# A decoder-layer step on one core: token rows transposed on VectorE, GpSimd's scaling moved, paced key gathers, and search counts between key copies

## The chip, the cores and the metric

The kernel runs on one core of one Trainium2 chip. The time is the device time of one launch in microseconds (us). The core has five engines with queues of their own: TensorE (PE; PEld is its weight load), VectorE (DVE), ScalarE (ACT), GpSimd (POOL) and SyncE (SP), which here only issues DMAs. They meet only at semaphores.

## The reference

The program is one layer of a hybrid decoder, for 2048 prompt tokens and 32 sample tokens (8 sequences of 4, each with 4096 past keys in pages of 128), width 1024, float32.

```python
xn = rmsnorm(h, norm1_w)                    # x * lax.rsqrt(mean(x*x) + EPS) * w, by token
q, k, v, q_idx, k_idx, w_idx, z, xbc, dt_raw = project(xn, w_in)      # one product, columns split
s = einsum('bthd,bsd->bths', q_idx, k_idx) * (IDX_DIM ** -0.5)        # indexer: 4 heads of 64
score = einsum('bths,bth->bts', relu(s), w_idx) * (IDX_HEADS ** -0.5)
_, idx = lax.top_k(score, topk)                                      # the 256 best keys of each query
y = bias + sum(xp[:, j:j + T] * w[j] for j in range(4))              # causal convolution of xbc, silu
```

Attention over the chosen keys, a Mamba-2 scan of the convolved columns, an output projection and a mixture of experts follow; the change doesn't touch them.

## The kernel before

`trunk_step` (L3237) runs the stages one after another, with a barrier of all engines between two: project, ssd_prompt (the scan), ssd_sample, score_sample, attend_prompt, attend_sample, mix_out, experts, combine.

**project** takes the prompt in four groups (NG) of four tiles (GROUP) of 128 tokens, then the 32 sample tokens. The whole of w_in stays in SBUF (w, eight slices of 128 rows). For each group:

- SyncE loads x, one DMA a tile (L313 for group 0, L343 after), tokens in partitions. ScalarE squares each tile with a running sum (`squares`, L653), DVE makes means (L446), GpSimd raises them to -0.5 (L398) and multiplies each tile by its tokens' values (L401), TensorE transposes it in eight 128x128 pieces into two PSUM banks (`turn`, L760), and DVE copies these out with a multiplication by norm1_w (`turned_out`, L452) into xT, which has the channels in partitions. TensorE does this for group g+1 only after all products of group g, since there is one xT.
- TensorE then runs 14 chunks (`chunk`, L779: 16 matmuls of 512 tokens, some 7 us; in the order CHUNKS) for the columns that are wanted channel-major. ScalarE evacuates each (`evac`, L677). The last six are the convolution's: DVE does numbers 0, 2 and 4 (L459 to L469), GpSimd 1, 3 and 5 (L408 to L418), ScalarE the silu (L682). They go out through two buffers, so a convolution waits for the store of the one two before.
- Token-major columns follow, tile by tile: rw (L800; DVE copies it out in `row_out`, L477 to L481) and z (L805; ScalarE copies it, `z_copy`, L688, through two PSUM banks, so TensorE's z of tile 2 waits for the copy of tile 0).
- TensorE computes index scores of the group before beside the chunks (L793), ScalarE and DVE weigh them (L697, L500).

**The search.** The 256th best score of each query is found bit by bit, 31 bits for each of four tiles: for each bit DVE forms a candidate (L524), counts the scores above it for its two tiles (L504), ScalarE does two others with Sign and a sum (L703), and DVE takes or drops the bit (L529, L532). Group g works on the scores of group g-1; the tables BESIDE and ROWS say how many steps stand beside each chunk and each token-major tile (in group 2: two beside each of the last ten chunks, and 4, 4, 3, 0 in the tiles). All of these stand in the engines' order as written, so a late instruction holds what is behind it. Then DVE makes the masks (`masks`, L538 to L562, `drop_mask`, L1763 to L1771) and SyncE stores them; SyncE's order has the mask stores of the group before, then the x loads, then the qT stores from the staging buffers of ScalarE's first evacuations. Group 3's scores are searched on through ssd_prompt, ssd_sample and score_sample (LATE = 24).

At the start TensorE also makes eight rows of the relative-position bias (L812) for the `skew` stores, six of them after the transposes. At the end `turn`, `turned_out` and the rest are done once more for the sample tokens, then their products (L861) and DVE's and ScalarE's copies (L613 to L621, L739, L741).

**ssd_sample** has GpSimd gather indexer keys of the past by indirect DMA (L1334), four for each sequence (MG), 256 KB each, for five sequences (FIRST_KEYS), and then take a power (L1336) for the norm of the stage's output, which DVE applies (L1447) and SyncE stores (L1325). **score_sample** gathers the other three sequences' (L1553). In its loop over the eight sequences TensorE transposes the keys (L1686), ScalarE copies them out of PSUM in four pieces (`copies`, L1569), TensorE makes the scores SB (L1702), ScalarE takes their Relu into sw (L1578), and TensorE sums over heads into X (L1713). After the Relu of the first four sequences ScalarE does the two counts of one step of the prompt's search (L1561) for DVE (L1613 to L1624); behind the last step DVE makes the last four masks.

## Time and profile before

| | |
|---|---|
| runs | 3378.36, 3387.21, 3387.21 us (median 3387.21) |
| profiled execution | 3389.14 us, span 3387.3 |
| granted TensorE clock, mean | 0.908 |
| busy share, PE / DVE / ACT / POOL | 82% / 48% / 31% / 24% |
| project | 5 to 791 us; first product 38.88; groups 1, 2, 3 begin at 201.03, 370.42, 558.45 |
| PE busy in group 0 and group 1 | 160.16 of 162.1 us, 164.51 of 169.4 us |
| ssd_prompt, ssd_sample | 791 to 965, 965 to 1003.6 us |
| score_sample | 1003.6 to 1097.9 us (94.3) |
| its key copies of sequences 1 to 5 start at | 1011.63, 1022.42, 1030.42, 1040.05, 1049.62 |

The span runs from the first to the last instruction of the profiled execution, and the times in all rows count from its start. A row of the timeline is one instruction, or several of one kind in a run (x4), with what it waited for in brackets: [0.85 <-DVE pj_xT L452] says that the engine was idle for 0.85 us before it and that DVE's line 452 released it. A q behind an engine's name is its queue or sequencer. Rows by form give a group's busy time, the mean of one in ns, and the idle time ahead.

### The profile page before, as it was taken

The numbers are of one execution on the slowest core, as the hardware profiler recorded it, in microseconds if no ns is written. First come the engines' busy times: TensorE is split into PE (matmuls) and PEld (weight loads), VectorE is DVE, ScalarE is ACT, GpSimd is POOL, SyncE is SP. The second block draws the span as 40 slices with busy tenths as digits, with TensorE's granted clock in tenths as the row PEclk, the third lists the DMA queues.
The fourth block names the chain that finished last, engine by engine and source line by source line (L and its number), as shares of the span: only waits on it lengthen the run. The fifth ranks groups of instructions, "written<-read, shape, count | busy, mean of one in ns | idle before, by whom it ended". The sixth has DMA issues, their size and how long they took to land. (4 is left out here: it accounts for less than half of the span.)

```text
span 3387.3 us, 43104 instructions
## 1 busy us (share of the span) xinstructions
PE 2793.7 (82%) x14178; PEld 1358.1 (40%) x14179; DVE 1616.9 (48%) x3740; ACT 1040.6 (31%) x1887; POOL 813.5 (24%) x940
## 2 busy tenths in 40 slices
PE   7999997986965666786776769996999999999960
PEld 3545454353542334454554544443333333333320
DVE  1136477686866678887663333445111111111117
ACT  1123263563334569874453320010000000000002
POOL 1404031123550323223232410000111111111126
PEclk9999999997867868998997889997999999999985
DMA  5010101012341111100002856542788668886758
GB/s 206 29 48 27 58 16 44 22 39 61 107 130 50 55 29 33 36 29 11 13 13 59 274 162 194 168 153 65 272 298 292 244 226 298 302 288 245 268 189 333
DMA packets 239488, 456.08 MB, mean 135 GB/s; under 512 B 39212, under 2 KB 92958, under 8 KB 239342
## 3 DMA queue, kind: packets, MB, share of 16 engines
q1 hardware_dynamic: 195838, 334.50, 28.8%
q0 software_dynamic: 27872, 89.48, 8.5%
q10 hardware_dynamic: 15632, 30.29, 2.4%
q8 instruction: 75, 1.23, 0.2%
q14 instruction: 71, 0.58, 0.1%
HBM read 368.53 MB, written 85.65 MB: 134 GB/s over the span
## 5 line engine op out<-in xcount | busy, mean ns | idle before, releaser
L779 PE MATMUL pj_cm<-pj_xT,pj_w 128*64 128x512 f32 (+1 forms) x1216 | 397.7, 602 | 5.7 <-ACT pj_xst L677 3.2
L3039 DVE TENSOR_TENSOR ex_hid<-ex_sg,ex_pgu 128x256 f32<-128x256 f32 x83 | 35.0, 421 | 586.3 <-ACT ex_sg L2999 586.3
L3068 PE MATMUL ex_pgu<-pre_down_wgu,ex_xT 128*64 128x512 f32 x1312 | 293.5, 600 | 13.4 <-DVE ex_xT L3035 13.4
L3068 PE MATMUL ex_pgu<-ex_wgu,ex_xT 128*64 128x512 f32 x1344 | 297.7, 595 | 0.0
L2221 PE MATMUL ap_SB<-keep_kT,ap_qs 64*128 64x512 f32 (+3 forms) x640 | 173.3, 634 | 110.9 <-DVE ap_m L2153 80.4
L779 PEld LDWEIGHTS pj_cm<-pj_xT,pj_w 128*64 128x64 f32 (+1 forms) x1216 | 154.3, 164 | 241.7 <-issue 232.1
L2232 PE MATMUL ap_TB<-keep_const,ap_L 128*128 128x128 f32 x1088 | 173.9, 302 | 70.4 <-ACT ap_PT L2014 48.7
L2002 ACT ACTIVATE ap_L<-ap_L,ap_nm 128x128 f32<-128x128 f32 (+15 forms) x128 | 153.2, 1197 | 198.1 <-DVE ap_nm L2158 187.4
L2232 PEld LDWEIGHTS ap_TB<-keep_const,ap_L 128*128 128x128 f32 x1088 | 128.1, 151 | 151.7 <-ACT ap_L L2002 62.3
L2991 POOL DMA_INDIRECT ex_xg<-xn,ex_cur x168 | 161.0, 958 | 104.2 <-issue 104.2
L703 ACT ACTIVATE se_U<-se_sc,se_cand 128x512 bf16<-128x512 f32 (+4 forms) x141 | 162.1, 1151 | 59.8 <-DVEq L525 59.7
L2014 ACT ACTIVATE ap_PT<-ap_TB 128x512 f32<-128x512 f32 (+3 forms) x320 | 155.6, 529 | 72.9 <-PE ap_TB L2232 71.3
L2241 PE MATMUL ap_OB<-ap_PT,keep_V 128*64 128x128 f32 x2176 | 153.9, 302 | 21.0 <-ACT ap_PT L2014 21.0
L504 DVE TENSOR_SCALAR_CACHE_REDUCE se_U<-se_sc,se_cand 128x384 bf16<-128x384 f32 (+7 forms) x162 | 165.0, 1050 | 12.6
L3003 ACT ACTIVATE ex_hT<-ex_ph 128x256 f32<-128x256 f32 x83 | 31.8, 383 | 441.2 <-issue 440.2
L3068 PEld LDWEIGHTS ex_pgu<-pre_down_wgu,ex_xT 128*64 128x64 f32 x1312 | 91.2, 138 | 186.6 <-issue 172.8
L2988 POOL COPY ex_cur<-pre_rows 128x2 int32 x84 | 15.4, 183 | 617.8 <-DVE ex_xT L3035 617.7
L3068 PEld LDWEIGHTS ex_pgu<-ex_wgu,ex_xT 128*64 128x64 f32 x1344 | 92.8, 137 | 174.9 <-issue 174.9
L2241 PEld LDWEIGHTS ap_OB<-ap_PT,keep_V 128*64 128x64 f32 x2176 | 136.8, 153 | 59.9 <-ACT ap_PT L2014 41.8
L2999 ACT ACTIVATE ex_sg<-ex_pgu 128x256 f32<-128x256 f32 x83 | 31.8, 383 | 403.4 <-PE ex_pgu L3068 403.4
L3084 PE MATMUL ex_py<-ex_wd,ex_hT 128*64 128x512 f32 x672 | 151.4, 592 | 2.3 <-ACT ex_hT L3003 2.3
L3084 PE MATMUL ex_py<-pre_down_wd,ex_hT 128*64 128x512 f32 x656 | 147.7, 592 | 0.0
(552 smaller groups left out, 4631.4 us busy)
## 6 DMA issues: line engine op xcount, KB each, us to landing
pre_down_wgu<-in_w_gate SPq DMA_DIRECT2D x16, 2048.0 KB, 9.4
pre_down_wgu<-in_w_up SPq DMA_DIRECT2D x16, 2048.0 KB, 15.1
pre_down_wd<-in_w_down SPq DMA_DIRECT2D x16, 2048.0 KB, 9.6
ex_wgu<-in_w_gate SPq DMA_DIRECT2D x16, 2048.0 KB, 8.9
ex_wgu<-in_w_up SPq DMA_DIRECT2D x16, 2048.0 KB, 14.7
ex_wd<-in_w_down SPq DMA_DIRECT2D x16, 2048.0 KB, 9.7
yslot<-ex_y ACTq DMA_DIRECT2D x166, 128.0 KB, 6.5
pj_x<-in_x_prompt SPq DMA_DIRECT2D x16, 512.0 KB, 5.3
```

The lines of the kernel that those rows point to most:

```text
L504: v.tensor_scalar(hits[s][:, 0:keys(h, s)], row_of(h, s), cand[:, s:s + 1].bitcast(F32), None, op, ALU.add, accum_out=cnt[:, s:s + 1])
L703: act_e.activation(hits[s][:, 0:keys(h, s)], row_of(h, s), ACT.Sign, bias=cand[:, s:s + 1].bitcast(F32), scale=-1.0, accum_out=cnt[:, s:s ...
L779: mm = pe.matmul(cm[u % 2][cols * n:cols * n + cols, 0:width_], w[:, k, c0:c0 + cols], xT[:, k, 0:width_], start=(k == 0), stop=(k == KD - 1))
L2002: s_.activation(L[:, u % 2, e, 0:n], L[:, u % 2, e, 0:n], ACT.Exp, bias=nm[:, h:h + 1], accum_out=rs[:, i % 2, h:h + 1]).then_inc(exp_ok, 1)
L2014: s_.activation(PT[:, e, o:o + w], TB[t % 2][:, 0:w], ACT.Copy).then_inc(pt_ok, 1)
L2221: pe.matmul(SB[:, 2 * (use % 2) + e, 0:w], qs[hs, i % 2, c, :], keep["kT"][hs, o:o + w], start=True, stop=True).then_inc(s_ok, 1)
L2232: mm = pe.transpose(TB[t % 2][:, j:j + P], L[:, u % 2, e, o + j:o + j + P], ident)
L2241: mm = pe.matmul(OB[HD * e:HD * e + HD, P * c:P * c + P], keep["V"][:, kb, HD * e:HD * e + HD], PT[:, e, P * kb:P * kb + P], start=(kb == ...
L2991: pool.indirect_dma_start(xg[:, hh, :], None, quarters, bass.IndirectOffsetOnAxis(ap=cur[:, hh:hh + 1], axis=0)).then_inc(sm["xg_in"], 16)
L3039: v.tensor_tensor(hid[:], sg[:], pgu[:, DE // 2:DE], ALU.mult).then_inc(sm["hid_ok"], 1)
L3068: mm = pe.matmul(pgu[BR * t:BR * t + BR, :], xT[:, k, :, :], wgu[par][:, k, :, 256 * t:256 * t + 256], start=(k == 0), stop=(k == KD - 1))
L3084: mm = pe.matmul(py[BR * t:BR * t + BR, :], hT[:, k % 2, k // 2, :], wd[par][:, k, 512 * t:512 * t + 512], start=(k == 0), stop=(k == 3))
```

## The change

- x is loaded with four DMAs a tile, each a quarter of the columns into 32 partitions: partition 32q+i has columns 256q to 256q+255 of tokens i, 32+i, 64+i and 96+i. norm1_w is loaded as four broadcasts, and the rows of w_in are taken in the order that fits (`w_rows`). The sums of squares are made by quarters (16 pieces of 128x256 on ScalarE a group), beside chunk 4 instead of after the convolutions, and added over the four partitions of a token by one matmul with the constant same_row (`sums`), which DVE's means (position 9) read.
- GpSimd raises 16 columns instead of 4 and scales with two tensor_tensor a tile, by the token's value and by norm1_w, ahead of its convolution 5 instead of after it. For group 0 DVE does the scaling.
- The transposes on TensorE and their copies are gone; DVE transposes 32x32 blocks of a whole tile with one instruction (`turn`), in the loop of `row_out`, after the tile's z, for the next group. The sample tokens go the same way within group 3.
- The skew stores go behind the first qT stores, six of the bias rows between the halves of the first three chunks.
- The gathers wait so that no more than two are outstanding (`gather_keys`, with two semaphores for each sequence).
- In score_sample the two counts of a search step stand before the third and the fourth key copy of the next sequence instead of after the Relu.

```diff
+            def load_rows(s, src):
+                groups = src.shape[0] // 32
+                for q in range(4):
+                    sp.dma_start(x[32 * q:32 * q + 32, s, 0:256 * groups].rearrange("p (h c) -> p h c", h=groups),
+                                 src[:, 256 * q:256 * q + 256].rearrange("(h i) c -> i h c", i=32)).then_inc(x_in[s], 16)
             for s in range(GROUP):
-                sp.dma_start(x[:, s, :], xp[0, s * P:(s + 1) * P, :]).then_inc(x_in[s], 16)
+                load_rows(s, xp[0, s * P:(s + 1) * P, :])
...
+            for q in range(4):
+                sp.dma_start(n1[32 * q:32 * q + 32, :], io["norm1_w"][0:1, 256 * q:256 * q + 256].to_broadcast([32, D // 4])).then_inc(par_in, 16)
+            w_rows = io["w_in"][0].rearrange("(q k j) c -> k q j c", q=4, j=32)
...
-            sp.wait_ge(vec_cp, HEADS)
-            for h in range(HEADS):
-                sp.dma_start(io["skew"][h].rearrange("(q c) -> q c", c=384), vec[:, h, :]).then_inc(skew_w, 16)
...
+                if g == 0:
+                    sp.wait_ge(vec_cp, HEADS)
+                    for h in range(HEADS):
+                        sp.dma_start(io["skew"][h].rearrange("(q c) -> q c", c=384), vec[:, h, :]).then_inc(skew_w, 16)
...
-            def normalise(g, parts, subs):
+            def powers(g, cols):
                 pool.wait_ge(mean, g + 1)
-                pool.tensor_tensor(rstd[0:parts, :], ms[0:parts, :], half[0:parts, :], ALU.pow).then_inc(powd, 1)
+                pool.tensor_tensor(rstd[:, 0:cols], ms[:, 0:cols], half[:, 0:cols], ALU.pow).then_inc(powd, 1)
                 pool.wait_ge(powd, g + 2)
+            def normalise(g, subs, groups):
+                powers(g, 4 * (subs - 1) + groups)
+                each = [P, groups, D // 4]
                 for s in range(subs):
-                    pool.tensor_scalar(x[0:parts, s, :], x[0:parts, s, :], rstd[0:parts, s:s + 1], None, ALU.mult).then_inc(normed, 1)
+                    here = x[:, s, 0:256 * groups].rearrange("p (h c) -> p h c", h=groups)
+                    pool.tensor_tensor(here, here, bc(rstd[:, 4 * s:4 * s + groups].unsqueeze(2), each), ALU.mult)
+                    pool.drain()
+                    pool.tensor_tensor(here, here, bc(n1[:].unsqueeze(1), each), ALU.mult).then_inc(normed, 1)
...
-            normalise(0, P, GROUP)
+            powers(0, 4 * GROUP)
+            pool.wait_ge(par_in, 16 * 6)
             pool.wait_ge(bits_in, 16 * 6)
             for g in range(NG):
                 for m in range(1, CT, 2):
+                    if m == CT - 1:
+                        normalise(g + 1, GROUP if g + 1 < NG else 1, 4 if g + 1 < NG else 1)
                     conv(g, m)
-                if g + 1 < NG:
-                    normalise(g + 1, P, GROUP)
-            normalise(NG, DEC, 1)
...
-            def means(g, parts, n):
-                v.wait_ge(sq, n)
-                v.tensor_scalar(ms[0:parts, :], ssq[0:parts, :], 1.0 / D, EPS, ALU.mult, ALU.add).then_inc(mean, 1)
-            def turned_out(g, parts, subs):
-                for s in range(subs):
-                    for hf in range(2):
-                        v.wait_ge(turned, 2 * (g * GROUP + s) + hf + 1)
-                        v.tensor_tensor(xT[:, 4 * hf:4 * hf + 4, s * P:s * P + parts],
-                                        tp[hf][:].rearrange("p (k t) -> p k t", t=P)[:, :, 0:parts],
-                                        bc(n1[:, 4 * hf:4 * hf + 4].unsqueeze(2), [P, 4, parts]), ALU.mult).then_inc(xt_ready, 1)
+            def means(g, cols):
+                v.wait_ge(summed, g + 1)
+                v.tensor_scalar(ms[:, 0:cols], tp[0][:, 0:cols], 1.0 / D, EPS, ALU.mult, ALU.add).then_inc(mean, 1)
+            def turn(g, s, groups):
+                if g:
+                    v.wait_ge(normed, 1 + (g - 1) * GROUP + s + 1)
+                    v.wait_ge(z_done, (g - 1) * GROUP + s + 1)
+                v.transpose(xT[:, :, s * P:s * P + 32 * groups].rearrange("p k (h i) -> p h k i", i=32),
+                            x[:, s, 0:256 * groups].rearrange("p (h k j) -> p h k j", h=groups, j=32)).then_inc(turned, 1)
...
-            means(0, P, GROUP)
-            turned_out(0, P, GROUP)
+            means(0, 4 * GROUP)
+            v.wait_ge(powd, 2)
+            for s in range(GROUP):
+                for h in range(4):
+                    here = x[:, s, 256 * h:256 * h + 256]
+                    v.scalar_tensor_tensor(here, here, rstd[:, 4 * s + h:4 * s + h + 1], n1[:], ALU.mult, ALU.mult)
+                v.drain()
+                turn(0, s, 4)
...
+                    if m == 9:
+                        means(g + 1, 4 * GROUP if g + 1 < NG else 1)
...
-                if g + 1 < NG:
-                    means(g + 1, P, (g + 2) * GROUP)
                 for s in range(GROUP):
                     row_out(g * GROUP + s, s, P)
+                    if s and g + 1 < NG:
+                        turn(g + 1, s - 1, 4)
+                    if s == 2 and g + 1 == NG:
+                        turn(NG, 0, 1)
                     if g:
                         steps(h, *steps_rows(g, s))
+                if g + 1 < NG:
+                    turn(g + 1, GROUP - 1, 4)
...
-            means(NG, DEC, NG * GROUP + 1)
             last = sum(BESIDE[NG - 1]) + sum(ROWS[NG - 1])
-            steps(NG - 2, last, last + 2)
-            turned_out(NG, DEC, 1)
-            steps(NG - 2, last + 2, last + 4)
+            steps(NG - 2, last, last + 4)
...
-            def squares(g, parts, subs):
+            def squares(g, subs, groups):
                 for s in range(subs):
                     act_e.drain()
-                    act_e.wait_ge(x_in[s], 16 * g + 16)
-                    act_e.activation(junk[0:parts, :], x[0:parts, s, :], ACT.Square, accum_out=ssq[0:parts, s:s + 1]).then_inc(sq, 1)
+                    act_e.wait_ge(x_in[s], 64 * g + 64)
+                    for h in range(groups):
+                        part = slice(256 * h, 256 * h + 256)
+                        act_e.activation(junk[:, part], x[:, s, part], ACT.Square, accum_out=ssq[:, 4 * s + h:4 * s + h + 1]).then_inc(sq, 1)
...
+                    if m == 4:
+                        squares(g + 1, GROUP if g + 1 < NG else 1, 4 if g + 1 < NG else 1)
...
-            def turn(n, s, parts):
-                pe.wait_ge(normed, n + 2)
-                for hf in range(2):
-                    pe.wait_ge(xt_ready, 2 * n + hf + 1)
-                    for k in range(4):
-                        mm = pe.transpose(tp[hf][:, k * P:k * P + parts], x[0:parts, s, (4 * hf + k) * P:(4 * hf + k + 1) * P],
-                                          ident[0:parts, 0:parts])
-                    mm.then_inc(turned, 1)
+            def sums(g, cols):
+                pe.wait_ge(sq, 4 * GROUP * g + cols)
+                if g:
+                    pe.wait_ge(mean, g)
+                pe.matmul(tp[0][:, 0:cols], keep["same_row"], ssq[:, 0:cols], start=True, stop=True).then_inc(summed, 1)
+            def bias_rows(h):
+                if h >= 2:
+                    pe.wait_ge(vec_cp, h - 1)
+                pe.matmul(zp[h % 2][:, 0:384], rbb[:, h, :], keep["bucket_prompt"][0:BUCKETS, :], start=True, stop=True).then_inc(vec_ok, 1)
...
+            sums(0, 4 * GROUP)
             pe.wait_ge(rb_ok, 1)
-            for h in range(HEADS):
-                if h >= 2:
-                    pe.wait_ge(vec_cp, h - 1)
-                pe.matmul(zp[h % 2][:, 0:384], rbb[:, h, :], keep["bucket_prompt"][0:BUCKETS, :], start=True, stop=True).then_inc(vec_ok, 1)
-                if h == 1:
-                    for s in range(GROUP):
-                        turn(s, s, P)
+            bias_rows(0)
+            bias_rows(1)
             for g in range(NG):
-                if g:
-                    for s in range(GROUP):
-                        turn(g * GROUP + s, s, P)
-                pe.wait_ge(xt_ready, (g + 1) * (2 * GROUP) + FREE)
+                pe.wait_ge(turned, (g + 1) * GROUP)
...
+                    if m == 8:
+                        sums(g + 1, 4 * GROUP if g + 1 < NG else 1)
                     chunk(g, CHUNKS[m], GW, 0, KD // 2)
+                    if g == 0 and m < 3:
+                        bias_rows(2 * m + 2)
                     for s, kc in blocks[0:1]:
                         index_products(g - 1, s, kc)
                     chunk(g, CHUNKS[m], GW, KD // 2, KD)
+                    if g == 0 and m < 3:
+                        bias_rows(2 * m + 3)
...
+def gather_keys(pool, kid, view, idx, kid_in, b0, b1):
+    for b in range(b0, b1):
+        for m in range(MG):
+            if m >= 2:
+                pool.wait_ge(kid_in[b][m % 2], 16 * (m // 2))
+            elif b > b0:
+                pool.wait_ge(kid_in[b - 1][m], 16 * MG // 2)
+            pool.indirect_dma_start(kid[:, b, m, :], None, view, bass.IndirectOffsetOnAxis(ap=idx[:, b, m:m + 1], axis=0)).then_inc(kid_in[b][m % 2], 16)
...
-            def steps(k0, k1):
-                for k in range(k0, k1):
-                    s.wait_ge(sm["cand_ok"], k + 1 - K0)
-                    for i in range(MINE, GROUP):
-                        s.activation(hits[i][:, 0:keys(i)], row_of(i), ACT.Sign, bias=cand[:, i:i + 1].bitcast(F32), scale=-1.0, accum_out=cnt[:, i:i + 1])
-                    s.drain().then_inc(sm["acnt_ok"], 1)
-            def copies(b):
+            def counts(k):
+                s.wait_ge(sm["cand_ok"], k + 1 - K0)
+                for i in range(MINE, GROUP):
+                    s.activation(hits[i][:, 0:keys(i)], row_of(i), ACT.Sign, bias=cand[:, i:i + 1].bitcast(F32), scale=-1.0, accum_out=cnt[:, i:i + 1])
+                    if i + 1 < GROUP:
+                        yield
+                s.drain().then_inc(sm["acnt_ok"], 1)
+                yield
+            def copies(b, between):
                 for m in range(MG):
+                    if m in (2, 3):
+                        next(between, None)
...
-            copies(0)
+            copies(0, iter(()))
             for b in range(B):
+                between = counts(K0 + b) if b < BITS - LATE - K0 else iter(())
                 if b + 1 < B:
-                    copies(b + 1)
+                    copies(b + 1, between)
                 s.wait_ge(sm["s_ok"], b + 1)
                 if b >= 2:
                     s.wait_ge(sm["st"], b - 1)
                 s.activation(sw[:, b % 2, :].rearrange("p (q j k) -> p k j q", j=4, k=2), SB[:].rearrange("p k (j q) -> p k j q", j=4), ACT.Relu).then_inc(sm["r_ok"], 1)
-                if b < BITS - LATE - K0:
-                    steps(K0 + b, K0 + b + 1)
```

## Rows read from the trace of the kernel before

**Rows 1.** Windows of groups 2 and 3: start:end, length, busy time by engine, clock, DMA, GB/s

```profile
370.40:558.40 188.00, 174.98 (x656) 88.34 (x656) 126.51 (x320) 101.63 (x188) 42.87 (x32) 0.96 0.09 32
558.40:791.00 232.60, 196.61 (x797) 93.51 (x797) 176.45 (x344) 113.87 (x177) 33.24 (x28) 0.92 0.09 30
```

**Rows 2.** Timeline of the opening: start us, length us, engine, line, operation, [idle before]

```profile
5.58 1.76 SPq L313 DMA_DIRECT2D pj_x<-in_x_prompt  x4
...
16.32 11.32 POOL L401 TENSOR_SCALAR pj_x<-pj_x,pj_rstd 128x1024 f32<-128x1024 f32 x4
...
30.91 8.04 PE L812 MATMUL pj_zp<-keep_const,se_sc 32*128 32x384 f32 x12 [1.25 <-DVE se_U L575]
```

**Rows 3.** Timeline of TensorE at the joints into group 1 and group 3

```profile
187.59 7.11 PE L805 MATMUL pj_zp<-pj_w,pj_xT 128*128 128x512 f32 x16
...
201.03 1.51 PE L779 MATMUL pj_cm<-pj_xT,pj_w 128*64 128x512 f32 x6 [0.85 <-DVE pj_xT L452]
...
551.80 5.86 PE L760 MATMUL pj_tp<-keep_const,pj_x 128*128 128x128 f32 x24 [8.02 <-DVE pj_xT L452]
```

**Rows 4.** Timelines of ScalarE, TensorE and GpSimd late in groups 1 and 2

```profile
328.17 0.58 ACT L688 ACTIVATE pj_zst<-pj_zp 128x512 f32<-128x512 f32 x1
...
343.09 2.39 PE L805 MATMUL pj_zp<-pj_w,pj_xT 128*128 128x512 f32 x5
...
433.14 0.60 ACT L677 ACTIVATE pj_xst<-pj_cm 128x512 f32<-128x512 f32 x1 [1.17 <-PE pj_cm L779]
...
486.25 1.28 POOL L418 TENSOR_TENSOR pj_act<-pj_act,pj_tap 128x512 f32<-128x512 f32 x1
...
495.99 0.79 POOL L414 TENSOR_SCALAR pj_act<-pj_xst,pj_cw 128x512 f32<-128x512 f32 x1 [2.63 <-DMA xactT<-pj_act]
...
505.39 1.27 POOL L418 TENSOR_TENSOR pj_act<-pj_act,pj_tap 128x512 f32<-128x512 f32 x1
...
512.15 0.58 ACT L688 ACTIVATE pj_zst<-pj_zp 128x512 f32<-128x512 f32 x1
```

**Rows 5.** Groups of GpSimd by form: busy us, mean ns, idle before

```profile
L418 POOL TENSOR_TENSOR pj_act<-pj_act,pj_tap 128x512 f32<-128x512 f32 x36 | 46.5, 1291 | 5.6 <-issue 0.4
L990 POOL TENSOR_TENSOR sp_tridA<-keep_const,keep_dA 128x1024 f32<-128x1024 f32 x17 | 34.5, 2028 | 58.0 <-PE sp_seg L1196 46.6 <-DVEq L1102 11.5
L995 POOL TENSOR_TENSOR sp_rstd<-sp_ms,sp_half 128x2 f32<-128x2 f32 x16 | 11.2, 698 | 27.9 <-DVE sp_ms L1128 27.8
L398 POOL TENSOR_TENSOR pj_rstd<-pj_ms,pj_half 128x4 f32<-128x4 f32 x4 | 4.1, 1036 | 32.2 <-DVE pj_ms L446 32.2
```

**Rows 6.** Groups of DVE and ScalarE by form, of shapes like those added

```profile
L2793 DVE STREAM_TRANSPOSE mo_xnT<-mo_xq 128x1024 f32<-128x1024 f32 x16 | 19.3, 1208 | 0.1
L500 DVE SCALAR_TENSOR_TENSOR se_sc<-se_U,keep_widx,se_sc 128x256 f32<-128x256 f32 x12 | 5.8, 485 | 4.8 <-ACT se_U L697 3.9
L1055 ACT ACTIVATE sp_junk<-sp_y 128x256 f32<-128x256 f32 x32 | 13.3, 417 | 56.8 <-DVE sp_y L1165 55.2 <-issue 0.4
```

**Rows 7.** Timeline of the end of project

```profile
767.23 1.06 PE L760 MATMUL pj_tp<-keep_const,pj_x 32*128 32x32 f32 x8 [12.62 <-POOL pj_x L401]
...
771.57 12.75 PE L861 MATMUL pj_rw<-pj_w,pj_xT 128*32 128x512 f32 x112 [3.28 <-DVE pj_xT L452]
...
779.33 0.23 DVE L532 SCALAR_TENSOR_TENSOR se_ub<-se_took,se_bits_i,se_ub 128x4 int32<-128x4 int32 x1
```

**Rows 8.** The gathers of ssd_sample: durations and landings of line 1334, then its timeline's end

```profile
L1334 POOL DMA_INDIRECT kid_kid<-in_cache_kidx,keep_idx x20: 942/946/3197, 970.7 to 997.4; - x20
...
DMA to landing us min/median/max: 3.3/3.6/5.6
...
998.36 0.74 POOL L1336 TENSOR_TENSOR sd_rstd<-sd_ms,keep_half 32x2 f32<-32x2 f32 x1
999.13 0.87 DVE L1447 SCALAR_TENSOR_TENSOR smp_yo<-sd_y,sd_rstd,sd_normw 32x256 f32<-32x256 f32 x2 [1.81 <-POOL sd_rstd L1336]
```

**Rows 9.** Timelines of ScalarE and DVE in score_sample, fourth turn of its loop

```profile
1035.94 1.57 ACT L1561 ACTIVATE se_U<-se_sc,se_cand 128x1536 bf16<-128x1536 f32 x1
...
1040.05 1.09 ACT L1569 ACTIVATE ss_KI<-ss_TB 128x512 f32<-128x512 f32 x2 [2.45 <-PE ss_TB L1686]
...
1047.30 0.16 DVE L1622 TENSOR_TENSOR se_took<-se_cnt,se_lim 128x4 int32<-128x4 f32 x1 [5.85 <-ACTq L1562]
```

More of the change, by code:

```diff
@@ L851, in _ @@
             mm.then_inc(st_turned, 1)
-            turn(n, 0, DEC)
-            pe.wait_ge(xt_ready, 2 * n + 2 + FREE)
+            pe.wait_ge(turned, n + 1)
             pe.wait_ge(rw_free, FREE + n)
@@ L1680, in turn @@
             def turn(b):
-                pe.wait_ge(kid_in[b], 16 * MG)
+                for i in range(2):
+                    pe.wait_ge(kid_in[b][i], 16 * MG // 2)
                 for m in range(MG):
@@ L3256, in trunk_step @@
         keep["raw_in"], keep["smp_st"] = a.sem("raw_in"), a.sem("smp_st")
-        keep["kid_in"] = [a.sem(f"kid_in{b}") for b in range(DEC_B)]
+        keep["kid_in"] = [[a.sem(f"kid_in{b}{i}") for i in range(2)] for b in range(DEC_B)]
         keep["const_n"] = 16
```

46 lines of the change are left out of this document (18 added, 28 removed).

## The prediction

> **What bounds the kernel now.** I read first the windows of the stages, cut where the work of a group begins [rows 1]. TensorE is busy 175.0 of 188.0 us in group 2 and 196.6 of 232.6 in group 3 (97% in group 1, the table of stages): in project TensorE sets the pace where no search runs beside it, and from group 2 on something else takes a growing share. A stage ends in a barrier of all engines, so what it gains or loses moves everything behind it one for one, and nothing after score_sample is edited. I then read the timeline at the joints. The opening loads x in four DMAs, squares, scales on GpSimd, then transposes [rows 2]. At the joint of groups 0 and 1 TensorE's z, started at 187.59, ends near 194.5 after its 7.11 us; transposes follow, and the products come back at 201.03, and at the joint before group 3 it waits another 8.0 us, for DVE, which was held by the search [rows 3]. In group 2 ScalarE waits only 1.17 us before an evacuation, and its copy of z (512.15) opens the eleven search steps of the row part, after which group 3 can start; in group 1 that copy stands at 328.17 while TensorE needs it by 343.09 [rows 4]. Near the end of project TensorE waits 12.6 us for the sample tile's scaling, and the search ends at 779.3 [rows 7]. In ssd_sample DVE waits for GpSimd's power, which is queued behind 20 gathers [rows 8]; in score_sample DVE waits for ScalarE's counts, and its masks are what ends last [rows 9].
>
> All sums are against the profiled execution, 3389.14 us (span 3387.3); the median of the runs shown is 1.9 us below it.
>
> **Opening of project.** x comes in 16 DMAs. Four take 1.76 us to issue, so 16 take 7.0 and the last is out at 12.6 [rows 2]; with some 5 us to land, squares (0.42 each, rows 6, four a tile) end near 17.8. The sum over rows on TensorE and the means take it to 18.9. The power over 16 columns: 1.036 us for 4 and 0.698 for 2 [rows 5] give 0.17 a column, so 3.0 us and 22. DVE then does 16 scalings of 128x256 and 4 transposes of 128x1024: 0.485 and 1.208 us [rows 6] (0.41 in a run), so 11.8 us. TensorE starts near 34.1 where it started at 38.9: **-4.8**. The six bias rows that filled 8.04 us before the start [rows 2] move between the chunks: 16 matmuls of 512 columns take 7.11 us [rows 3], so two of 384 take 0.67, six pairs 4.0 (at most 8.0 if they keep their old pace), and the sums 0.3: **+4.3**. The w DMAs are issued 6 us later; the first quarter still lands before 34.
>
> **Joints into groups 1 and 2.** 32 transposes and their 8 evacuations go: 6.5 us up to 201.03 [rows 3]. What is late next is DVE's last transpose: the last row part, 0.9 us after TensorE's last rw (which z follows for 7.11), then 1.2. It waits also for the last z (its tile's z reads xT), so 1.2 + 0.4 stay: **-4.9**, twice. TensorE's sums and the waits add 0.4. Group 2 begins 10 us early.
>
> **What is moved on GpSimd.** Normalising goes ahead of conv 5. It was four operations, 11.3 us, behind all convs. It becomes a power (3.0) and eight tensor_tensor of 128x1024. That form with such operands isn't shown; below it lie two of 128x512 at 1.27 [rows 4] or 128x1024 at its best, 1.9 (mean 2.028) [rows 5], above 2.84, L401's time for one. I take 2.25 with a drain, so 4.6 a tile, 18.4 in all, 21.4 with the power; the bounds are 18 and 26. Conv 5, silu 5 and with it the copy of z(0) come that much later. In group 1 the copy, 328.17 before, moves by +21.4, less the 4.9 us of squares that no longer stand ahead of it (four of ScalarE at 1.23) and less GpSimd's wait for a store ahead of conv 5, some 2.7 us (2.63 in group 2, rows 4): to 342.0, where TensorE needs it at 343.1. So groups 0 and 1 lose nothing, by 2 and 1.2 us.
>
> In group 2 it does not fit. Conv 3 ends at 487.5; +3.0 +18.4 = 509.0; conv 5 takes 10.7 (495.99 to 506.66 [rows 4]): 519.8. ScalarE's 16 squares now stand in the middle of the group: 16 x 0.42 and 4 drains, 7.4 us, where it has 1 us of slack a chunk and 4.7 in all until then, so TensorE stalls 2.2 us. The copy of z(0) comes at 523 instead of 512.15. From it the eleven steps of 3.37 us, the last row part and the transposes take 43 us, no transposes on TensorE behind them: group 3 would start at 566 where it started at 558.45: **+7.5**. Bounds: 0 if GpSimd is at its lower end and the search catches up, +12 at its upper. Net of the 10 us: group 3 starts 2.5 us early.
>
> **Group 3 and end.** Its sample loads are 3 DMAs more ahead of the qT stores, for which ScalarE waited 22 us behind the mask stores: 3 x 0.44 = +1.3; sums and squares +0.6: **+1.9**. At the end the sample tile is turned long before; TensorE's 12.6 us wait [rows 7] goes, and what is late next is the search, that ended at 779.3 and is freed of the square and the two evacuations in its way (1.2 us). DVE's and ScalarE's copies of the sample rows follow it directly instead of waiting for TensorE, whose 12.8 us of sample products began only after that wait: **-4.0** (0 to -5).
> Project: -4.8 + 4.3 - 9.8 + 0.4 + 7.5 + 1.9 - 4.0 = **-4.5**, say -5; range -12 to +4.
>
> **Gathers two at a time.** 20 gathers were issued every 1.25 us (0.946 and 0.30) and landed 3.6 us after their start, 3.3 at the least, 5.6 at the most [rows 8]. Each now waits for the one two before: 1.85 us each. 19 x 1.85 + 0.95 from 970.7 is 1006; the power behind them began at 998.36 and DVE waited 1.81 us for it [rows 8]. The chain power, DVE, store, barrier moves with it; the stores of the state that ended beside it cover 2 us: **+5.5** (+2 at 3.3 us with cover, +11 at 4.4 and more). The 12 of score_sample are needed 40 us later and cost nothing.
>
> The Trainium skill ("DMA: Bandwidth & Descriptors", Anatomy of one DMA) fits such a transfer as 2.0 us plus bytes/436e3, 2.6 us for these 256 KB; the landings of this trace are 1 us above it. By that figure the pace would be 1.3 us and the edit +0.6.
>
> **Counts between key copies.** A step's two Sign counts (1.44 and 1.57 us with reads, 3.0) stood behind the Relu, beside TensorE's X, SB and transposes, with ScalarE idle 2.45 us before the next copies [rows 9]. Now they stand before copies 2 and 3, and the Relu, for which TensorE waits, comes 3.0 us later in each of four turns. A turn of 8.0 to 9.6 us (the starts of the copies, in the table of stages) becomes 11 to 12.6. The four results come at -2.4 (the first count is earlier), +0.7, +3.7 and +6.6 against before. DVE took the last at 1047.30 after 5.85 us of waiting [rows 9], so threshold and masks move with it: **+6.6** (+4 to +9). TensorE's loop ends 12 us later, near 1092, still ahead of the last mask at 1100.
>
> **Sum:** 3389.1 - 5 + 5.5 + 6.6 = 3396.2; less 1.9 for the median, **3394.3**.
>
> **Rivals.**
> *GpSimd too slow (slower).* Its tensor_tensor reads two SBUF operands and ranged from 1.9 to 2.56 us; at 2.56, 24 us of normalising eat the margins of 2 and 1.2 us: +2, +2.9 and +4.1 in groups 0, 1 and 2, so 3403. It decides from 2.35 us an operation. For it: the spread behind the mean 2.028; against it: conv's adds are steady at 1.29 [rows 5].
> The Trainium skill ("GPSIMD Engine Reference", Specifications) has GpSimd share its SBUF interfaces with VectorE where that reads two SBUF inputs; the steady adds beside a busy search speak against much of that here.
> *The sample stages hide it.* The landings are quicker with two in flight, the count is overlapped by TensorE's clock or data waits: those two terms together cost 1 us or less: 3383. For it: landings were measured with up to three in flight; against it: DVE's waits in [rows 9] leave no room.
> *Joints without a price.* In group 2 the copy of z is no later, because squares fit into ScalarE's waits and normalising runs at 1.9 us: project -17 to -20, sample stages +12: 3379 to 3382. If the sample stages are cheaper too, 3370.
> *It doesn't do it.* TensorE still waits at the joints because DVE reaches its last transpose late in every group; it saves 2 instead of 4.9: 3400.
>
> **How the numbers follow.** The forecast 0.46 (3387 to 3402), GpSimd 0.17, hidden 0.15, without a price 0.12, joints 0.10. A measurement can't tell 0.3% (10 us: 3377 to 3397) from no change. Faster: most of the last part of "without a price", a third of "hidden", some of the forecast's low tail, 0.19. Slower: all but a little of GpSimd and joints, a tenth of the forecast's high side: 0.31. Same 0.50. Range 3376 to 3407: below and above lie 1 in 10 each.
>
> **What would show it.** TensorE's first product near 34; joints of 1.5 us; group 2 starting near 360 and group 3 near 556; ScalarE's first z copy of group 2 near 513 in the new time; GpSimd's eight operations at 2.25; gathers at a pitch of 1.85, the power 7 us after where it was in its stage; copies every 11 us in score_sample. It is wrong if group 3 starts before 551 or after 562, or if score_sample is not longer than 94.3 us.

## The result and the profile after

The changed kernel takes 3479.37 us (median of 8), the kernel before 3382.22 us (median of 8): ratio 1.0286, 95% interval 1.0271 to 1.0302. It is slower by some 97 us; 3394.3 us was forecast, with a range up to 3407. The profiled execution of the changed kernel has a span of 3474.5 us, 87.2 more than that of before. Most of the 10 us between the two differences lies in the kernel before: its profiled execution took 3389.14 us, 6.9 above the median of its eight runs (the forecast had subtracted 1.9).

The table is made from the starts of the stages' first rows and of TensorE's first product of each group, in both traces (us; score_sample is counted from GpSimd's first gather in it, at 1004.2 in the kernel before):

| stretch | before | after | difference | forecast |
|---|---|---|---|---|
| start to first product | 38.9 | 40.4 | +1.5 | -4.8 |
| group 0, with the joint behind it | 162.2 | 220.4 | +58.2 | -0.6 |
| group 1, with its joint | 169.4 | 177.0 | +7.6 | -4.5 |
| group 2, with its joint | 188.0 | 195.1 | +7.1 | +7.5 |
| group 3 and end of project | 233.6 | 229.1 | -4.6 | -2.1 |
| ssd_prompt | 173.4 | 171.2 | -2.2 | 0 |
| ssd_sample | 38.8 | 49.2 | +10.5 | +5.5 |
| score_sample | 93.6 | 101.0 | +7.4 | +6.6 |

So 60 of the 87 us lie before group 1, and 1.6 behind score_sample. Timeline of SyncE's queue in the changed kernel (start, length, what is issued):

```profile
5.64 7.47 SPq L318 DMA_DIRECT2D pj_x<-in_x_prompt  x16
...
15.94 13.13 SPq L329 DMA_DIRECT2D pj_w<-in_w_in  x8
29.11 22.72 SPq L331 DMA_DIRECT2D pj_w<-in_w_in  x8
51.88 12.13 SPq L333 DMA_DIRECT2D pj_cw<-in_conv_w  x4
...
65.22 25.15 SPq L337 DMA_DIRECT2D pj_w<-in_w_in  x8
90.42 33.26 SPq L318 DMA_DIRECT2D pj_x<-in_x_prompt  x16
123.72 8.79 SPq L358 DMA_DIRECT2D qT<-pj_stage  x4
```

The x loads, which I had watched, take 7.5 us, near the 7.0 of the forecast (4 took 1.76, [rows 2]). The 24 loads of w_in, as many and as large as before, take 61 us to issue instead of 13. Behind them stand the loads of x for group 1 and the stores of qT, and ScalarE's third evacuation waits for its staging buffer until such a store has landed. From TensorE's timeline and the windows of the same kernel (last three columns: clock, DMA share, GB/s):

```profile
131.55 2.90 PE L807 MATMUL pj_cm<-pj_xT,pj_w 128*128 128x512 f32 x3 [55.30 <-ACT pj_stage L704]
...
66.00:76.00 10.00, 10.00 (x46) 3.08 (x42) 0.56 (x1) 0.00 (x0) 0.18 (x1) 1.00 0.25 91
76.00:86.00 10.00, 0.25 (x2) 0.00 (x0) 0.00 (x0) 0.00 (x0) 0.00 (x0) 0.65 0.25 105
```

The share is the reading that gives it away: 0.25 of the DMA engines, at 91 to 105 GB/s, for most of 75 us, with SyncE held up all the while. The bytes are those of before, so three idle quarters of the engines beside a full queue point to how the transfers are laid out. In the kernel before the same bytes come like this:

```profile
16.00:26.00 10.00, 7.07 (x26) 4.81 (x24) 2.77 (x4) 0.00 (x0) 9.90 (x5) 1.00 1.02 336
36.00:46.00 10.00, 10.00 (x31) 3.25 (x32) 1.75 (x4) 0.00 (x0) 0.00 (x0) 1.00 1.01 383
```

**Group 1.** The joint is 1.4 us where it was 6.3 (the last row below, where [rows 3] had transposes), as forecast, yet the group is 7.6 us longer. TensorE's waits in the changed kernel, from which the other large one behind the first product can be read:

```profile
PE pj_cm L807 <- ACT pj_stage L704: 55.3, 1, 55.3
...
PE pj_rw L828 <- DVE keep_dtr L498: 15.2, 1, 15.2
...
PE pj_cm L807 <- DVE pj_xT L470: 2.8, 2, 1.4
```

The same wait for keep_dtr was 2.92 us before. DVE comes to its copies of rw behind the masks, and these are stretched while GpSimd scales. GpSimd and DVE in the changed kernel, in order of time:

```profile
370.48 5.81 DVE L486 SCALAR_TENSOR_TENSOR pj_act<-pj_xst,pj_cw,pj_act 128x512 f32<-128x512 f32 x3
370.99 1.99 POOL L417 TENSOR_TENSOR pj_x<-pj_x,pj_rstd 128x1024 f32<-128x1024 f32 x1
...
382.52 2.35 POOL L419 TENSOR_TENSOR pj_x<-pj_x,pj_n 128x1024 f32<-128x1024 f32 x1
382.70 2.19 DVE L572 TENSOR_TENSOR se_ub<-se_hi,se_lo 128x1 int32<-128x1 int32 x1
...
384.83 1.89 POOL L417 TENSOR_TENSOR pj_x<-pj_x,pj_rstd 128x1024 f32<-128x1024 f32 x1
384.96 1.78 DVE L574 TENSOR_TENSOR se_cand<-se_ub,se_xb 128x1 int32<-128x1 int32 x1
```

And the same two DVE instructions in the kernel before:

```profile
316.69 0.55 DVE L555 TENSOR_TENSOR se_ub<-se_hi,se_lo 128x1 int32<-128x1 int32 x1
317.32 0.16 DVE L557 TENSOR_TENSOR se_cand<-se_ub,se_xb 128x1 int32<-128x1 int32 x1
```

An instruction on one element a partition takes 2.19 us: it starts 0.18 us after GpSimd's 382.52 and ends at 384.89, with GpSimd's at 384.87. The next takes 1.78 us and ends (386.74) with the next of GpSimd (386.72). That looks like a wait for the other engine's whole instruction, not like slow work. The larger ones fit: of the three in the first row, which take 0.75 us each where nothing holds them, the second ends 0.55 us after GpSimd's 372.98, and the third 0.55 us after its next end, 375.74. GpSimd's power just before, also with two inputs but of 16 columns (367.98 to 370.91), held none: DVE's rows beside it have their usual lengths. Convolution 4 and masks took 310.5 to 333.3 (22.8 us) before and 370.5 to 405.6 (35.1 us) here.

**ssd_sample.** GpSimd's and DVE's rows at its end, against [rows 8], where DVE waited 1.81 us:

```profile
1076.61 0.94 POOL L1303 DMA_INDIRECT kid_kid<-in_cache_kidx,keep_idx  x1 [1.10 <-DMA kid_kid<-in_cache_kidx,keep_idx]
1077.59 0.74 POOL L1371 TENSOR_TENSOR sd_rstd<-sd_ms,keep_half 32x2 f32<-32x2 f32 x1
...
1078.36 0.87 DVE L1482 SCALAR_TENSOR_TENSOR smp_yo<-sd_y,sd_rstd,sd_normw 32x256 f32<-32x256 f32 x2 [12.87 <-POOL sd_rstd L1371]
```

**score_sample.** DVE's last wait for ScalarE's counts, against the 5.85 us of [rows 9]:

```profile
1132.46 0.16 DVE L1659 TENSOR_TENSOR se_took<-se_cnt,se_lim 128x4 int32<-128x4 f32 x1 [9.68 <-ACTq L1597]
```

### The profile page after: what moved, and what is told of

Read it like the earlier page. It is cut to its first block and busy times, and to the rows that moved or that the text cites. A ratio compares the mean times of both kernels' runs of the same rounds, so it can differ in the third digit from the quotient of the medians.

```text
span 3474.5 us, 43028 instructions
## 1 busy us (share of the span) xinstructions
PE 2773.3 (80%) x14052; PEld 1339.5 (39%) x14053; DVE 1637.1 (47%) x3739; ACT 1050.2 (30%) x1983; POOL 826.7 (24%) x949
## 5 line engine op out<-in xcount | busy, mean ns | idle before, releaser
L807 PE MATMUL pj_cm<-pj_xT,pj_w 128*64 128x512 f32 (+1 forms) x1216 | 405.7, 611 | 94.1 <-ACT pj_stage L704 55.3
L730 ACT ACTIVATE se_U<-se_sc,se_cand 128x512 bf16<-128x512 f32 (+4 forms) x141 | 162.2, 1151 | 67.4 <-DVEq L542 66.9
```

Of the source, the lines that this page charges most:

```text
L730: act_e.activation(hits[s][:, 0:keys(h, s)], row_of(h, s), ACT.Sign, bias=cand[:, s:s + 1].bitcast(F32), scale=-1.0, accum_out=cnt[:, s:s ...
L807: mm = pe.matmul(cm[u % 2][cols * n:cols * n + cols, 0:width_], w[:, k, c0:c0 + cols], xT[:, k, 0:width_], start=(k == 0), stop=(k == KD - 1))
```

## The experiments

Lengths are from one profiled execution each unless a ratio is given; how far they repeat is at the end.

**The loads alone, in the kernel before.**

```diff
+            w_rows = io["w_in"][0].rearrange("(q k j) c -> k q j c", q=4, j=32)
-                sp.dma_start(w[:, k, 0:512], io["w_in"][0, k * P:(k + 1) * P, 0:512]).then_inc(w_q, 16)
+                sp.dma_start(w[:, k, 0:512], w_rows[k][:, :, 0:512]).then_inc(w_q, 16)
```

(and so for the other two parts.)

> The kernel before with one part of the change: its 24 loads of w_in take the rows in the changed order (outermost dimension 4); x and its transposes stay, so the products are those of mismatched rows, and only project's times up to group 1 are read. Theory A: issuing them takes 60 us instead of 13, the x, qT and skew transfers behind them on SyncE are late, group 1 starts near 260 instead of 201.03. Theory C (the 64 loads of x with 1 KB runs, or the skew stores' new place, hold SyncE's queue): group 1 starts within 10 us of 201.

```profile
PE pj_cm L780 <- ACT pj_stage L678: 56.8, 1, 56.8
...
16.00:26.00 10.00, 7.07 (x26) 4.81 (x25) 2.79 (x5) 0.00 (x0) 9.90 (x5) 1.00 0.26 100
```

Group 1 started at 259.76 (260.76 in the changed kernel, 201.03 before), TensorE waited 56.83 us for the staging buffer, and the rate was 98 to 105 GB/s while w_in came alone. This one edit brings 58.7 of the 59.7 us. x in 64 pieces and the moved skew stores are cleared.

Its total, 3388.98 us in one run, must not be read against this. At attend_prompt it was still 55.2 us behind the kernel before, but experts took 879 us instead of 920: with products of mismatched rows as its input that stage went through 80 tiles of tokens and not 84.

**The same rows by quarters.**

```diff
-            w_rows = io["w_in"][0].rearrange("(q k j) c -> k q j c", q=4, j=32)
-            for k in range(KD):
-                sp.dma_start(w[:, k, 0:512], w_rows[k][:, :, 0:512]).then_inc(w_q, 16)
+            w_rows = io["w_in"][0].rearrange("(q k j) c -> q j k c", q=4, j=32)
+            for q in range(4):
+                sp.dma_start(w[32 * q:32 * q + 32, :, 0:512], w_rows[q][:, :, 0:512]).then_inc(w_q, 16)
```

> The changed kernel, with w_in loaded by quarters: 12 DMAs of 32 partitions each (the partition is the outermost dimension of 32) instead of 24 of 128 partitions whose outermost dimension is 4. The runs of bytes in memory are the same. Theory A (a DMA is spread over the 16 DMA engines by its outermost dimension, so 4 gives a quarter of the bandwidth: 100 GB/s and a DMA share of 0.25 were seen): w_in arrives at 300 GB/s or more, the first product stands near 34 us, group 1 starts near 200 instead of 260.7, and the time falls by 60 us, to about 3418. Theory B (the jumps between rows or the short runs of bytes make it slow): the bandwidth stays near 100 GB/s and the time within 10 us of 3479.

3428.47 us, ratio to before 1.0143 (1.0115 to 1.0172): 51 us back, where 60 were expected. First product 34.84 (34.1 was forecast), group 1 at 210.95. All DMA engines were busy, but the rate was some half of the 336 to 417 GB/s that 128 rows reach:

```profile
16.00:26.00 10.00, 3.43 (x6) 1.66 (x6) 3.77 (x8) 2.42 (x12) 2.92 (x1) 1.00 1.04 201
26.00:36.00 10.00, 1.17 (x4) 0.53 (x6) 9.46 (x18) 0.00 (x0) 0.00 (x0) 1.00 1.05 208
```

Theory A gave the direction, and missed this: 201 GB/s at a share of 1.04, not 300.

**Quarters in smaller pieces, and from two queues.** The first cuts each load in two by k, alternating quarters; the second has `act_e.dma_start` issue quarters 2 and 3 behind `squares(0, GROUP, 4)`.

> As e1_w_quarters, where all 16 DMA engines were busy and yet moved only 205 GB/s. Here each load is cut in two by k and the quarters alternate, 8 DMAs for each part of w_in. Theory J (a DMA into 32 partitions is limited by what those partitions take in, and the engines work on one DMA at a time): still 205 GB/s, since the engines keep step, and group 1 within 2 us of 210.95. Theory K (DMAs to different quarters overlap when they are short): 250 GB/s or more, and group 1 near 203.

> As e1_w_quarters, with quarters 2 and 3 of w_in issued by ScalarE behind its first squares, so two queues write to different quarters of the partitions at a time (TensorE waits for the last part two chunks earlier). Theory J: the rate rises from 205 towards 350 to 400 GB/s and group 1 starts near 200. If the limit is in the reading of 32 separate rows, it stays near 205 and group 1 within 3 us of 210.95.

206 to 219 GB/s and group 1 at 208.5; 199 to 255 GB/s and group 1 at 207.7 (both without the window of the small conv_w loads, 149 and 158 GB/s). Neither came near 350: that one load goes after another does not explain the low rate of loads into 32 partitions. What does stays open.

**Evenly spaced rows.**

```diff
-            w_rows = io["w_in"][0].rearrange("(q k j) c -> k q j c", q=4, j=32)
+            w_rows = io["w_in"][0].rearrange("(p k) c -> k p c", k=KD)
...
-                            x[:, s, 0:256 * groups].rearrange("p (h k j) -> p h k j", h=groups, j=32)).then_inc(turned, 1)
+                            x[:, s, 0:256 * groups].rearrange("p (h j k) -> p h k j", h=groups, j=32)).then_inc(turned, 1)
```

> The changed kernel with another order of w_in's rows: partition p of slice k holds channel 8p+k instead of 256q+32k+j, so the 24 loads have 128 evenly spaced rows (outermost dimension 128), and DVE's transpose reads its columns with a step of 8. x is loaded as in the change. Theory A (the outermost dimension of 4 limits the load): the rate is 300 GB/s and more as before, the first product near 34, no wait of 55 us for the qT store, group 1 starts near 196 to 200 and the time is about 3410: what is left is the 20 us that sample stages and the masks of group 1 cost. If the jumps between rows were the cause, the rate stays at 100 to 200 GB/s and group 1 above 208. The transpose keeps its 1.24 us if the step costs nothing.

3416.48 us, ratio 1.0095 (1.0075 to 1.0115). The windows of this kernel:

```profile
16.00:26.00 10.00, 3.43 (x6) 1.67 (x6) 3.74 (x8) 2.47 (x12) 2.91 (x1) 1.00 1.01 325
36.00:46.00 10.00, 8.09 (x28) 2.49 (x30) 3.32 (x4) 0.00 (x0) 0.00 (x0) 1.00 1.02 417
```

In these two windows share and rate are those of before, with rows that also lie apart in memory. Jumps between rows are out as the cause. Group 1 started at 202.1, not at 196 to 200: the transpose with a step of 8 took 2.01 us instead of 1.24, so the first product stood at 37.9. For the same reason group 2 took 198.2 us, 3.1 more than with quarters.

**GpSimd's scaling: its place.**

```diff
                 for m in range(1, CT, 2):
-                    if m == CT - 1:
-                        normalise(g + 1, GROUP if g + 1 < NG else 1, 4 if g + 1 < NG else 1)
                     conv(g, m)
+                normalise(g + 1, GROUP if g + 1 < NG else 1, 4 if g + 1 < NG else 1)
```

> As e1_w_quarters, with GpSimd's scaling behind its convolution 5, where it stood before. Theory D (in groups 1 and 2 DVE's instructions with two SBUF inputs wait for GpSimd's 128x1024 tensor_tensor, which lies beside the masks of group 1): the masks and the last convolution of group 1 are no longer stretched, TensorE's wait for keep_dtr falls from 15.2 us to about 3, but the scaling now meets the transposes, which DVE must wait for: group 1 takes 165 to 172 us instead of 177, and group 2 is longer or shorter by less than 5. Theory E (the late silu 5 and z copy cost it): the same gain in group 2 as well, 7 us each.

A miss for both. Group 1 took 178.3 us (177.6 with the scaling ahead) and the wait for keep_dtr was 14.9: moved back, the scaling met the masks' larger instructions instead of the small ones.

```profile
338.19 3.01 DVE L1802 TENSOR_TENSOR_SCAN se_U<-se_U,se_zero 128x384 f32<-128x384 f32 x1
341.27 2.03 DVE L1804 SCALAR_TENSOR_TENSOR se_U<-se_U,se_need 128x384 f32<-128x384 f32 x1
343.37 2.54 DVE L1806 SCALAR_TENSOR_TENSOR se_sc<-se_sc,se_low,se_U 128x384 f32<-128x384 f32 x1
```

The second and third took 0.62 us each in the kernel before. Nor does it take two inputs on DVE. The last step of this mask reads one, and took 0.36 us before:

```profile
345.99 1.89 DVE L1808 TENSOR_SCALAR se_sc<-se_sc 128x384 f32<-128x384 f32 x1
```

So the price follows the overlap, wherever it is put. Group 2 was 2.1 us shorter than with the scaling ahead.

**GpSimd's scaling: its form.**

```diff
-                    pool.tensor_tensor(here, here, bc(rstd[:, 4 * s:4 * s + groups].unsqueeze(2), each), ALU.mult)
-                    pool.drain()
-                    pool.tensor_tensor(here, here, bc(n1[:].unsqueeze(1), each), ALU.mult).then_inc(normed, 1)
+                    for h in range(groups):
+                        here = x[:, s, 256 * h:256 * h + 256]
+                        ins = pool.tensor_scalar(here, here, rstd[:, 4 * s + h:4 * s + h + 1], None, ALU.mult)
+                    ins.then_inc(normed, 1)
```

> As e1_w_quarters, with GpSimd's two tensor_tensor a tile replaced by four tensor_scalar of 128x256, by the token's value only: the multiplication by norm1_w is left out for groups 1 to 3 and the sample tokens. Theory D (DVE's instructions with two SBUF inputs wait while GpSimd runs one with two): the masks of group 1 go back from 29.4 to about 20.6 us, TensorE's wait for keep_dtr from 15 us to about 3, and group 1 takes 165 us instead of 177.6; group 2 falls by 6 us as scaling is 7 us shorter. Theory E (only the place of the scaling matters): group 1 stays above 172.

Group 1 took 167.1 us (177.6), the wait for keep_dtr 4.9 us (13.5 in e1_w_quarters), group 2 191.4 (195.1). The same place, 3.3 us less of GpSimd's time, and in group 1 10.5 us back, 8.6 of them in that wait: with one input and 256 columns at a time GpSimd holds DVE far less. In group 2 the copy of z came 3.7 us earlier in the group, which accounts for all of the 3.7 us there; 3.3 of it can be the shorter scaling, so DVE's waits needn't have had a part.

```profile
320.50 14.94 POOL L418 TENSOR_SCALAR pj_x<-pj_x,pj_rstd 128x256 f32<-128x256 f32 x16
```

```profile
322.44 0.15 DVE L555 TENSOR_TENSOR se_cand<-se_ub,se_xb 128x4 int32<-128x4 int32 x1
...
324.99 0.16 DVE L572 TENSOR_TENSOR se_ub<-se_hi,se_lo 128x1 int32<-128x1 int32 x1
```

The rows of DVE lie within that stretch of GpSimd, and L572, 2.19 us in the changed kernel, takes 0.16. Some waiting is left: the next one, L574 (1.78 us in the changed kernel, 0.16 in the one before), took 0.36 here. In the kernel before, DVE's L524 at 519.30, on a few elements a partition and 0.17 us long at its shortest, took 1.13 us beside GpSimd's one-input L401.

**The sample stages.** First without the waits of `gather_keys`, then with the counts behind the Relu:

```diff
-            if m >= 2:
-                pool.wait_ge(kid_in[b][m % 2], 16 * (m // 2))
-            elif b > b0:
-                pool.wait_ge(kid_in[b - 1][m], 16 * MG // 2)
```

> As e1_w_quarters, with the waits of gather_keys taken out, so the gathers go every 1.25 us again. Theory F (the power queued behind 20 paced gathers ends ssd_sample): ssd_sample is 10 us shorter than with pacing, near 38.6 us, nothing else moves. Theory G (ssd_sample is longer for another reason, such as slower landings or the state stores): less than 3 us.

```diff
-                    if m in (2, 3):
-                        next(between, None)
...
+                for _ in between:
+                    pass
```

> As e1_w_quarters, with the two counts of a search step back behind the Relu. Theory H (they delay the Relu that TensorE waits for, so the last count and the masks behind it come 6 to 8 us later): score_sample is 6.5 us shorter than the 100.1 of e1_w_quarters, and its turns fall from 13 to about 10 us. Theory I (it is longer because the gathers are paced or the clock is lower): less than 2 us.

ssd_sample went from 48.9 us to 38.8, score_sample from 100.1 to 92.6. DVE's waits for the counts fell from 9.5 to 5.8 us, and the turns from 13 to 9.6. Each gives back what it had cost, and up to attend_prompt no other stage moved by more than 1 us, but for group 3 in the first (3 us; it differs by as much between other runs, see the end).

**All mended, with the two places of the scaling.** Evenly spaced rows, gathers unpaced, counts behind, one-input scaling (behind convolution 5 in the first kernel, ahead of it in the second), and norm1_w multiplied once into w_in by DVE:

```diff
+            def weigh(sem, c0, c1):
+                v.wait_ge(sem, 16 * KD)
+                for k in range(KD):
+                    ins = v.tensor_scalar(w[:, k, c0:c1], w[:, k, c0:c1], n1[:, k:k + 1], None, ALU.mult)
+                ins.then_inc(weighed, 1)
```

> As e9_rows_by_8, with the four other costs taken away: gathers unpaced, counts behind the Relu, GpSimd's scaling with one-input tensor_scalar (norm1_w is multiplied into w_in once, by DVE, as it lands) and behind convolution 5. Theory D and the sums of the earlier runs: group 1 near 196, groups 1 and 2 take 164.5 and 183 us (the joints' 4.9 us gained, nothing lost), the end gains 4 us: project 15 to 20 us shorter than before, sample stages as before, 3365 to 3372. If the squares beside chunk 4 or DVE's weighing of w_in cost something: 3375 to 3385.

> As e10_all_mended, with the scaling ahead of convolution 5 as in the change. Theory E (the late silu 5 and copy of z cost group 2): group 2 is 5 to 8 us longer than in e10_all_mended, group 1 the same within 2. If the one-input form is all that mattered: both groups within 1 us.

3383.69 us, ratio 1.0005 (0.9996 to 1.0015): no difference from the kernel before, where 11 to 18 us of gain were expected; the time lies in the second range, 3375 to 3385. Groups 1 and 2 took 167.2 and 186.1 us (169.4 and 188.0 before), group 3 started at 556.2 and project ended at 784.2 instead of 792.1. Less is gained than the first range supposed. The joints are 2.2 us instead of 6.3, not 1.4, since the last transpose has its step of 8. The first product stood at 38.8, no earlier than before: four such transposes cost 3.1 us, and the weighing of the first 512 columns, 3.22 us, comes ahead of it. Group 0 was 1.9 us longer, as the six bias rows among its chunks took 5.5 us. The 7.9 us gained in project do not show in the median at all. The profiled execution (3375.07) was the fastest of the twelve; where the others lost this gain isn't shown. With the scaling ahead of convolution 5 group 2 took 194.2 us, 8.1 more, and group 1 167.6: theory E holds in group 2, where the copy of z opens the eleven search steps.

**The bias rows, and how far lengths repeat.**

```diff
-            bias_rows(0)
-            bias_rows(1)
+            for h in range(HEADS):
+                bias_rows(h)
...
+            for h in range(HEADS):
+                act_e.wait_ge(vec_ok, h + 1)
+                act_e.activation(vec[:, h, :], zp[h % 2][:, 0:384], ACT.Copy).then_inc(vec_cp, 1)
```

> As e10_all_mended, with all eight bias rows on TensorE before the first product, where it waits for DVE, and their copies on ScalarE, which is idle there. Theory L (TensorE bound group 0, so six rows of 0.91 us among the chunks cost 5.5 us and DVE's copies 1 us at the start): group 1 starts near 196 instead of 202.9 and the time falls by 6 us, to about 3378. If SyncE's qT stores bound the first chunks instead: less than 2 us.

3371.26 us, ratio 0.9956 (0.9940 to 0.9973): the fastest of all, 12 us below the kernel before. Group 1 started at 197.7 (202.9), so theory L holds: group 0 was 5.2 us shorter. Only 5.3 of the 12 us against e10_all_mended are found in project, and the two profiled executions are equally long (3374.2 and 3373.3 us); the rest of the gain has no place yet. Group 1 was 2.6 us shorter as well, but its granted clock was 1.00 against 0.98, and the edit doesn't touch it.

> The kernel before once more, unchanged, to see how far the lengths of its stages differ from one profiled execution to the next. If they repeat: project within 1 us of 792.1, ssd_prompt within 1 of 173.4, score_sample within 1 of 93.6, and the 10.8 us by which e10_all_mended reaches attend_prompt earlier are its own. If they vary: ssd_prompt by 3 to 6 us, and the 10.8 us are partly chance, as equal medians suggest.

Project repeated within 1 us (791.2 to 792.1) and score_sample within 2 (91.9 to 93.6). ssd_prompt took 178.1 us instead of 173.4, at a granted clock of 0.81 instead of 0.83 (172.2 us at 0.83 in e10_all_mended, 178.7 at 0.80 in e12_bias_rows_first), and what follows score_sample was 7.2 us shorter. So the lengths of groups 0 to 2 are good to 1 us by this one repeat. Group 3 took 226.9 to 230.0 us in five kernels with the same code there, so the 2.5 us by which it beat its forecast may be chance. Behind project, 5 us and more are chance in a single profile, and the -2.2 us of ssd_prompt in the first table lies within that. Of the 10.8 us by which e10_all_mended reached attend_prompt earlier, the 7.9 in project are more than that chance, the rest is not.

## Why the prediction was wrong

**The step that failed: "The w DMAs are issued 6 us later; the first quarter still lands before 34."** I counted the loads of w_in, found the same number and the same bytes, and priced only their start. The first quarter was late already: DVE's last transpose for group 0 ended at 34.8, the first product stood at 40.4. The other two parts held SyncE's queue until 90, so that the first qT stores were issued at 123.7 instead of 48.3. None of the rivals had this either. What had changed was the loads' shape, from 128 evenly spaced rows to four runs of 32. It cost 58.7 us by itself, more than three times the width of the range given to project. The loads of x I did price piece by piece; there the 32 stands outermost and nothing went wrong.

The Trainium skill states the rule ("DMA: Bandwidth & Descriptors", Rules for kernel authors): the slowest dimension of a transfer's access patterns that is not 1 sets how many engines it uses, and an outermost dimension of c under 16 confines it to at most c. Here c is 4 and the trace agrees: a share of 0.25 and 91 to 105 GB/s, against 1.01 and 336 to 417 for 128 even rows. The same rule gives the quarters (outermost 32) all 16 engines, and their share was 1.04, but not their rate; no rule that I used explains the 201 GB/s.

**A rule that I weighed and set aside.** "Groups 0 and 1 lose nothing, by 2 and 1.2 us" was right for what it looked at: in group 1 the copy of z stood 0.5 us from its forecast place, and GpSimd's two forms took 1.94 and 2.38 us, 2.25 in my sum. The price lay on the other engine. The masks and convolution 4 were 12.3 us longer, and TensorE waited 15.2 us for keep_dtr. The argument against sharing rested on GpSimd's own adds, steady at 1.29 us [rows 5]; the engine that waits is DVE. The evidence was in the trace of before, in a row that I hadn't read for it:

```profile
321.40 1.26 POOL L418 TENSOR_TENSOR pj_act<-pj_act,pj_tap 128x512 f32<-128x512 f32 x1
```

```profile
321.46 1.36 DVE L1769 SCALAR_TENSOR_TENSOR se_sc<-se_sc,se_low,se_U 128x128 f32<-128x128 f32 x1
```

The same instruction for the next tile, with twice the columns, took 0.48 us; this one ends 0.16 us after GpSimd's. The Trainium skill has the rule ("GPSIMD Engine Reference", Specifications): GpSimd's SBUF interfaces are shared with VectorE, with contention where that has two SBUF inputs or runs in a 2-port mode. I cited the first half, and the trace agrees with it; that section doesn't say which engine waits. Whether the one-input rows that waited ran in such a mode no run shows. The rival "GpSimd too slow" had its place in GpSimd, so the mechanism was none of my rivals: up to 10.5 us of group 1, as the one-input form gave them back.

**Steps that held.** Opening, where w_in is in time (e1_w_quarters): -4.0 for -4.8, since the squares ended at 19.1, not 17.8. Joints: 6.3 to 1.4 us, -4.9 as forecast. Scaling: 21.4 us forecast, 21.2 measured (367.98 to 389.2). Group 2: z copy 11.4 us later in the group (10.9 forecast), group +7.1 (+7.5). End: -4.6 for -2.1, a difference that may be chance. Counts: +7.4 for +6.6, DVE's last wait 9.68 us, though the turns grew to some 13 us, and 12.6 at most had been forecast.

**Terms mis-sized.** The gathers: +10.5 for +5.5. They went every 2.0 us, not 1.85: landings took 3.4 us in the median, less than the 3.6 reckoned with, but the wake-ups behind them and one issue of 2.98 us came on top. (Before, too, one issue took 3.20 us, so the real pitch was 1.40 and not 1.25.) The power came 11.6 us later in its stage, and of this only 1 us was covered, not 2: DVE waited 12.87 us for it. One sum beside it is off: 19 steps of 1.3 us instead of 1.25 make +1.0, not +0.6. The bias rows: 0.91 us each among the chunks, 5.5 in all, for 4.0; and they filled time in which TensorE waits anyway, which the last kernel took back.

## What to carry to other kernels

When a load's rows are permuted, read the access pattern from the outside in: with 4 outermost, three quarters of the DMA engines idled here, in loads of 512 columns and of 1288; a share of 0.25 with the issuing queue held up was its mark in the windows. Choose the permutation so that the rows stay evenly spaced over the 128 partitions. Before work is put on GpSimd beside a busy DVE, look at DVE's shortest instructions beside GpSimd's two-input ones: if they end together, an overlap can cost up to a whole GpSimd instruction. Here short one-input instructions on GpSimd cost far less.

## What the runs showed of the hardware that was not expected

- Loads into 32 partitions with all DMA engines busy (share 1.04) moved 201 to 208 GB/s, and 199 to 255 from two queues; 128 evenly spaced rows moved 325 to 417. No run here shows why.
- DVE's instructions of one element a partition took 1.78 and 2.19 us beside GpSimd's two-input ones of 1024 columns and ended within 0.02 us of them; beside one-input ones of 256 columns they took 0.36 and 0.16. One-input instructions of DVE waited too: 1.89 us for 0.36. A two-input power of 16 columns on GpSimd held none.
- DVE's 128x1024 transpose took 1.24 us with contiguous columns and 2.01 us with a step of 8.
- A power of 16 columns on GpSimd took 2.93 us in the median and 3.38 at the most (changed kernel); the slope of 0.17 us a column had said 3.0.
